# Moving six late conditioning groups out of the first expert table into the holes of the norms and of the recurrent output

**Profile.** How to read it: one execution, slowest core, us unless ns; L and a number is a source line. 1 busy time by engine, 2 the same in 40 slices (tenths; PEclk the granted TensorE clock), 3 DMA queues, 4 the chain that set the end, 5 groups by cost and what they waited for, 6 DMA issues and landing times.

```text
span 2079.8 us, 39848 instructions
## 1 busy us (share of the span) xinstructions
PE 2016.9 (97%) x14242; PEld 1778.7 (86%) x14242; DVE 1389.0 (67%) x2776; ACT 1251.4 (60%) x2232; POOL 833.3 (40%) x452
## 2 busy tenths in 40 slices
PE   6999899999999999999998979999999999999998
PEld 4778899999999977777778879999999997777776
DVE  3436569914555577777778564998466667877775
ACT  3544454445777767767764634555577777767674
POOL 1010037774666612223302410688577752222330
PEclk8999999999999999999999989999999999999999
DMA  9845447776656678888863534455644448888883
GB/s 348 285 156 179 152 133 246 245 249 238 212 202 215 211 264 297 291 308 289 300 215 122 165 124 163 140 184 184 211 160 153 161 156 288 295 302 300 300 290 114
DMA packets 125492, 459.92 MB, mean 221 GB/s; under 512 B 14016, under 2 KB 14544, under 8 KB 124352
## 3 DMA queue, kind: packets, MB, share of 16 engines
q1 hardware_dynamic: 102976, 377.14, 53.1%
q0 software_dynamic: 21504, 79.53, 10.4%
q10 hardware_dynamic: 896, 1.76, 0.2%
HBM read 449.93 MB, written 8.44 MB: 220 GB/s over the span
## 4 chain that ended last, share of the span: by engine, by line
PE 91%; DVE 4%; DMA 2%; ACT 2%; issue 1%; POOL 0%; SPq 0%; DVEq 0%; ACTq 0%
PE pu L1310 12%; PE pu L1315 12%; PE pm L1382 11%; PE pm L1384 11%; PE pm L1383 11%; PE pu L1311 11%; PE pu L1179 4%; PE pu L1181 4%; PE pu L1180 4%; PE pm L1345 3%; PE pm L1201 1%; PE pm L1646 1%; DMA arena<-in_ada 1%; DVE w_lo L1706 1%; DVE arena L2217 1%; DMA raw<-in_ada 1%
## 5 line engine op out<-in xcount | busy, mean ns | idle before, releaser
L755 ACT ACTIVATE w_hi<-raw 128x1024 fp32r<-128x1024 f32 x600 | 633.1, 1055 | 439.0 <-PE pm L1384 220.2
L1706 DVE TENSOR_TENSOR w_lo<-raw,w_hi 128x1024 fp32r<-128x1024 f32 x372 | 457.6, 1230 | 393.6 <-ACT w_hi L755 376.9
L1310 PE MATMUL pu<-hid_split,w_hi 128*128 128x256 f32 x2048 | 499.6, 285 | 0.0
L1311 PE MATMUL pu<-hid_split,w_hi 128*128 128x256 f32 x2048 | 491.8, 279 | 0.0
L1382 PE MATMUL pm<-w_hi,hid_split 128*128 128x512 f32 x1024 | 404.3, 395 | 2.8 <-DVE hid_split L1982 2.8
L1310 PEld LDWEIGHTS pu<-hid_split,w_hi 128*128 128x128 f32 x2048 | 385.7, 188 | 24.5 <-issue 24.5
L1384 PE MATMUL pm<-w_lo,hid_split 128*128 128x512 f32 x1024 | 402.3, 393 | 0.0
L1383 PE MATMUL pm<-w_hi,hid_split 128*128 128x512 f32 x1024 | 401.4, 392 | 0.0
L1311 PEld LDWEIGHTS pu<-hid_split,w_hi 128*128 128x128 f32 x2048 | 385.5, 188 | 0.0
L606 POOL TENSOR_TENSOR w_lo<-raw,w_hi 128x1024 fp32r<-128x1024 f32 x128 | 305.5, 2387 | 178.7 <-ACT w_hi L755 178.7
L578 POOL TENSOR_TENSOR w_lo<-raw,w_hi 128x1024 fp32r<-128x1024 f32 x104 | 249.3, 2398 | 190.7 <-ACT w_hi L755 190.7
(11 more groups left out here) (282 smaller groups left out, 2504.9 us busy)
## 6 DMA issues: line engine op xcount, KB each, us to landing
raw<-in_u_tab SPq DMA_DIRECT2D x256, 512.0 KB
raw<-in_v_tab SPq DMA_DIRECT2D x256, 512.0 KB
raw<-in_ada SPq DMA_DIRECT2D x80, 512.0 KB
raw<-in_wq SPq DMA_DIRECT2D x32, 512.0 KB
raw<-in_gla_in SPq DMA_DIRECT2D x24, 512.0 KB
raw<-in_rg_in SPq DMA_DIRECT2D x20, 512.0 KB
arena<-in_ada SPq DMA_DIRECT2D x8, 1024.0 KB, 16.6
arena<-in_gla_state POOLq DMA_DIRECT2D x8, 512.0 KB, 13.9
```

What stands on the lines that cost most here:

```text
L755: act.activation(w_hi[:, s2, :], raw[:, s4, :], ACT.Copy).then_inc(hi_done, 1)
L1310: mm(pu[:, s, 0:SEQ], w_hi[:, s % 2, kk * P:kk * P + P], hid_hi[:, kk, 0:SEQ], start=(kk == 0), stop=False)
L1311: mm(pu[:, s, 0:SEQ], w_hi[:, s % 2, kk * P:kk * P + P], hid_lo[:, kk, 0:SEQ], start=False, stop=False)
L1706: tt_(w_lo[:, s2 if l2 is None else l2, :], raw[:, s4, :], w_hi[:, s2, :].bitcast(F32), ALU.subtract).then_inc(lo_done, 1)
```

**Old kernel.**

| | before |
|---|---|
| time, median of 3 runs | 2082.8 us (2082.11 to 2084.62) |
| profiled execution's own time | 2081.56 us |
| its span | 2079.8 us |
| TensorE matmul busy | 2016.9 us (97%) |
| VectorE, ScalarE, GpSimd busy | 1389.0, 1251.4, 833.3 us |
| share of TensorE in the chain that ended last | 91% |
| DMA | 459.92 MB, mean 221 GB/s |

**Reference program.**

```python
cond = jax.nn.silu(c)
for i in range(DEPTH):
    mod = (cond @ p['ada_w'][i] + p['ada_b'][i]).astype(x.dtype).reshape(B, 6, D_MODEL)
    sh1, sc1, g1, sh2, sc2, g2 = [mod[:, j, None, :] for j in range(6)]
    hm = rms_norm(x, p['norm_mix_g'][i]) * (1 + sc1) + sh1
    ...
    x = x + g1 * mixed
    hm = rms_norm(x, p['norm_ffn_g'][i]) * (1 + sc2) + sh2
    x = x + g2 * peer_mixer(hm, p['peer_w_q'][i], p['peer_sub_keys'][i], p['peer_u'][i], p['peer_v'][i])
y = rms_norm(x, p['final_norm_g'])
```

**Change tried.** Groups 5 to 11 get buffers of their own in parts of the arena that are free at the time (`GAP_SLOTS`) and semaphores of their own. Groups 5 and 6 are summed after the square sums of the second norm, 8 and 9 after those of the third, 10 after the gates of the recurrent block, 11 after the square sums of the fourth; group 7 in one run before piece 8 of the first table. Their rows are turned in the projection that follows. The order of groups changes so that the gate of the first PEER is group 7 (`ADA_ORDER`). The first table of layer 0 goes back to the loops of layer 1. GpSimd issues the loads of the sample states one by one, after pieces 8 to 15 of the first projection. The square sums of the first norm stand between the sums of group 0, and the wait for the samples' low part moves behind the first conditioning piece of the first projection. ScalarE and VectorE get the matching copies and bias additions (cut here), and `mod_ready` waits follow the new order.

```diff
-EXP_AT = ((14, 32, 41), (15, 35, 47))
-TURN_AT = (23, 42)
...
+STATES_AFTER = 8
...
-ADA_BODIES = (8, 24, 40, 64, 80, 96, 112)
-ADA_AT = (0, 1, 3, 4, 6, 7, 9, 10)
-ADA_ROW, ADA_TURN, ADA_BIAS = (12, 14), (12, 14), 15
-ADA_FIRST = 5
-U0_ITEMS = []
-for _c in range(NKEY):
-    U0_ITEMS.append(("u", _c))
-    for _g, _b in enumerate(ADA_BODIES):
-        if _c - _b in ADA_AT:
-            U0_ITEMS.append(("ada", (ADA_FIRST + _g) * KD + ADA_AT.index(_c - _b)))
-U0_AT = {item: at for at, item in enumerate(U0_ITEMS)}
+ADA_ORDER = (1, 0, 2, 3, 4, 6, 7, 5, 8, 9, 10, 11)
+GAP_SLOTS = {5: (11520, 12544, 13568, 14592, 16640, 17664, 19200, 6912),
+             6: (0, 1024, 2048, 3072, 21376, 22400, 23424, 24448),
+             7: tuple(range(8192, 16384, D)), 8: tuple(range(21504, 29696, D)),
+             9: tuple(range(8640, 16832, D)), 10: tuple(range(21504, 29696, D)), 11: tuple(range(21504, 29696, D))}
+UV_ADA, UV_ADA_AT = 7, 8
...
+FIRST_SQUARES = {3: (0, 1, 2), 5: (3, 4, 5), 7: (6, 7)}
...
-        ada_acc, ada_turned = pm[:, 3, 0:2 * P], pm[:, 3, 2 * P:4 * P]
+        GAP_BANK = {5: 2, 6: 3, 7: 3, 8: 3, 9: 2, 10: 3, 11: 2}
+
+        def gap_slot(g, kk):
+
+            return area(GAP_SLOTS[g][kk], D)
+
+        def gap_acc(g):
+
+            return pm[:, GAP_BANK[g], 0:2 * P]
+
+        def gap_turned(g):
+
+            return pm[:, GAP_BANK[g], 2 * P:4 * P]
...
+            def gap_load(g, first, last):
+
+                for kk in range(first, last):
+                    sp_.dma_start(gap_slot(g, kk), ada[g * KD + kk]).then_inc(gap_in[g], 16)
...
+                if name == "wq0":
+                    sp_.wait_ge(st_out, 16 * NB)
+                    gap_load(6, 4, KD)
...
+                        if RING <= at - 4 < RING + 4:
+                            sp_.wait_ge(raw_used, 10 * KD)
+                            gap_load(10, 2 * (at - 4 - RING), 2 * (at - 4 - RING) + 2)
...
-                    if lay == 0:
-                        for at in range(RING, len(U0_ITEMS)):
-                            kind, c = U0_ITEMS[at - RING]
-                            if kind == "ada":
-                                sp_.wait_ge(raw_used, c + 1)
-                            else:
-                                u_freed(sp_, lay, c)
-                            kind, c = U0_ITEMS[at]
-                            src = ada[c] if kind == "ada" else u_tab[0, c]
-                            sp_.dma_start(raw[:, at % RING, :], src).then_inc(raw_full[at % RING], 16)
...
+                    if lay == 0:
+                        v_load(1, 11)
+                        for n in range(5):
+                            sp_.wait_ge(w_ready, 38 + 4 * n)
+                            gap_load(9, n, n + 1)
+                            v_four(11 + n)
...
+                        for n in range(5, KD):
+                            sp_.wait_ge(w_ready, 38 + 4 * n)
+                            gap_load(9, n, n + 1)
+                            v_four(11 + n)
+                        v_load(19, 23)
+                        for n in range(KD):
+                            sp_.wait_ge(w_ready, 88 + 4 * n)
+                            gap_load(8, n, n + 1)
+                            v_four(23 + n)
...
+                elif name in ("gla_out", "rg_out"):
+
+                    if name == "gla_out":
+                        sp_.wait_ge(ds_ready, NCH)
+                    for s in range(RING):
+                        if name == "gla_out":
+                            if s == 2:
+                                sp_.wait_ge(otr_ready, 5)
+                            gap_load(5 + s // 2, 4 * (s % 2) if s < 2 else 2 * (s - 2), 4 * (s % 2) + 4 if s < 2 else 2 * (s - 2) + 2)
+                        freed(sp_, name, s)
+                        sp_.dma_start(raw[:, s, :], srcs[name][RING + s]).then_inc(raw_full[s], 16)
+                        if name == "rg_out":
+                            if s == 0:
+                                sp_.wait_ge(raw_used, 11 * KD)
+                            gap_load(11, 2 * s, 2 * s + 2)
+                elif name == "wq0":
+                    for at in range(RING, total):
+                        freed(sp_, name, at - RING)
+                        sp_.dma_start(raw[:, at % RING, :], srcs[name][at]).then_inc(raw_full[at % RING], 16)
+                        if at >= 2 * RING:
+                            sp_.wait_ge(raw_used, 7 * KD)
+                            gap_load(7, at - 2 * RING, at - 2 * RING + 1)
...
+                pool.wait_ge(split_used, SPLIT["gla_in"] + STATES_AFTER + b)
                 pool.dma_start(s_in[:, b, :], gla_state[b]).then_inc(st_in, 16)
...
+            def gap_half(g, half):
+
+                ada_half(g, half, gap_acc(g))
+
+            def ada_step(c):
+
+                if UV_ADA_AT + 2 <= c < UV_ADA_AT + 4:
+                    gap_half(UV_ADA, c - UV_ADA_AT - 2)
+                if c == UV_ADA_AT + 6:
+                    ada_bias(UV_ADA, gap_turned(UV_ADA))
 
...
+            gap_half(8, 0)
...
+            def gap_sums(g):
+
+                pe.wait_ge(gap_in[g], 16 * KD)
+                for kk in range(KD):
+                    for part in range(4):
+                        last = mm(gap_acc(g)[32 * part:32 * part + NSEQ, :], cond[:, kk, :],
+                                  gap_slot(g, kk)[:, part * 256:part * 256 + 256],
+                                  start=(kk == 0), stop=(kk == KD - 1), skip_group_check=True)
+                    last.then_inc(raw_used, 1)
...
+                    if g == 0:
+                        for tile in FIRST_SQUARES.get(kk, ()):
+                            square_sum(0, tile)
...
+            def uv_ada():
+
+                pe.wait_ge(mod_ready, UV_ADA)
+                pe.wait_ge(s_evac, 9)
+                pe.wait_ge(hrep_done, 1)
+                gap_sums(UV_ADA)
...
+                        if first and s < 2 * len(gaps):
+                            ada_turn(gaps[s // 2], s % 2, gap_turned(gaps[s // 2]))
...
+                def u_four(first, last):
+                    with pe.Fori(first, last) as i:
+                        for s in range(4):
+                            u_early(i, s)
                 if lay == 0:
+                    u_four(0, UV_ADA_AT // 4)
+                    uv_ada()
+                    for c in range(UV_ADA_AT, UV_ADA_AT + 8):
+                        u_early(c // 4, c % 4)
+                        if UV_ADA_AT + 3 <= c < UV_ADA_AT + 5:
+                            ada_turn(UV_ADA, c - UV_ADA_AT - 3, gap_turned(UV_ADA))
+                    u_four(UV_ADA_AT // 4 + 2, 6)
...
-            for kk in range(KD):
-                square_sum(0, kk)
...
-            pe.wait_ge(smp_low, 1)
             for j in range(24):
                 for a in MIX_ADA[j]:
                     if a == 32:
                         pe.wait_ge(mod_ready, 3)
                     ada_chunk(a, *mix_load("ada", a), pu[:, ADA_BANK[a // KD], :])
+                if j == 0:
+                    pe.wait_ge(smp_low, 1)
...
+            pe.wait_ge(stn_ready, HEADS * NB)
+            pe.wait_ge(mod_ready, 5)
+            for g in (5, 6):
+                gap_sums(g)
             peer(0)
 
 
             pe.wait_ge(ones_set, 2)
             for kk in range(KD):
                 square_sum(2, kk)
+            pe.wait_ge(mod_ready, 8)
+            for g in (8, 9):
+                gap_sums(g)
...
+                    if c < 4:
+                        ada_turn(8 + c // 2, c % 2, gap_turned(8 + c // 2))
                 else:
+                    if c == 0:
+                        pe.wait_ge(mod_ready, 10)
                     rg_gate(c)
+            pe.wait_ge(gate_evac, 2 * RT)
+            gap_sums(10)
             pe.wait_ge(rg_side, 48)
             for o in range(KD):
...
+                if o < 2:
+                    ada_turn(10, o, gap_turned(10))
                 if o >= 2:
                     square_sum(3, o - 2)
             for kk in (KD - 2, KD - 1):
                 square_sum(3, kk)
+            pe.wait_ge(mod_ready, 11)
+            gap_sums(11)
             peer(1)
...
```

More of the change, by code:

```diff
@@ L47 @@
 PICKS = PH // 4 * TOPK
[L48 to L49 removed]
+EXP_AT = (15, 35, 47)
 W_SCALE = 32768.0
@@ new lines, in _ @@
+                    with sp_.Fori(1, POOL_LOWS // RING + 1) as i:
+                        for s in range(RING):
+                            sp_.wait_ge(lo_pool, i * RING + (lay * POOL_ALL - RING + s + 1))
+                            sp_.dma_start(raw[:, s, :], u_tab[lay, i * RING + s]).then_inc(raw_full[s], 16)
+                    for c in range(POOL_LOWS, EARLY):
+                        u_freed(sp_, lay, c)
+                        sp_.dma_start(raw[:, c % RING, :], u_tab[lay, c + RING]).then_inc(raw_full[c % RING], 16)
@@ new lines, in _, with v_four @@
+                    with sp_.Fori(1, LATE // RING) as i:
+                        for s in range(RING):
+                            sp_.wait_ge(lo_pool, i * 4 + (lay * POOL_ALL + POOL_LOWS + s - 3))
```

(119 more changed lines are left out.)

104 lines of the change are left out of this document (25 added, 79 removed).

**After the run.** Run time went down by 1.8%.

The changed kernel took 2046.38 us (median of 4 runs, 2042.23 to 2047.42) against 2083.71 us (2082.11 to 2085.03) for the kernel before, run beside it: a ratio of 0.9821, 95% interval 0.981 to 0.9833, or 37.3 us less. The profiled executions differ by 34.9 us (spans of 2079.8 and 2044.9 us), so the trace accounts for 2.4 us less than the medians: the profiled execution of the kernel before, 2081.56 us, was shorter than each of the four timed ones. With an interval wholly under 1 the change is clear of noise; it is 1.8% faster, where 2.1% was forecast.

A forecast was written before the change was run, and what follows sets the result against it. TensorE was taken to bound the first table stage. From 2082.8 us: 41 off for the table, 3 for the clock, 5 for the start, plus 3 for turns and 2 for a late load, gives 2038.8; forecast 2039 us, range 2030 to 2050.

The forecast's parts named there:

- the size of a group: Conditioning groups: half a group, 16 matmuls, takes 1.05 us in one run, so a group is about 2.1 us of TensorE.
- the term for the start: From 29 to 59 us: the sample states' 12 us of transfer leave, part of TensorE's idle time goes, 5 us less.
- The first table: First table stage, 311 to 729 us: only group seven stays there, so the stage falls by about 41 us.
- the 44 us between the layers: First table stage, 418 us against 374 us in the second layer: the seven strewn groups cost 44 us, 6.3 us each.
- group seven as one piece, about 3 us: First table: group seven stays as one piece, 2.1 us of TensorE, about 3 us with turns and switching.
- just fit: Holes of the second and third norms: TensorE busy 3.93 of 10 and 6.63 of 12 us; two groups, 4.2 us, fit.
- The holes: Where TensorE idles, six groups go: 3 us gained by the clock, 3 lost to turns, 2 to a late load.
- 3 us back by the clock: Holes: the groups keep the clock up, 0.75 and 0.88 there before; 1 us gained per hole, 3 us in all.
- The charge for the late half of group 6: Its load is requested when the hole opens, 2.1 MB beside a DMA already at 0.62: 2 us lost.
- The turns: Moved groups' turns stand in projections bounded by TensorE: 12 of 0.3 us, 3 us lost.

**Why the prediction was right in its time, and which terms were off.**

The forecast was 2039 us, range 2030 to 2050; measured were 2046.38 us, 37.3 us less than before where 44 had been summed. The direction and the place were right, the size of a group and the term for the start were not, and the table's was a little too large.

**The main cause.** TensorE's own time for conditioning sums strewn over the first table of layer 0 was the cost, and it is gone from there. In the kernel before, with the 56 weight loads of these groups left out but the sums kept, the kernel took 2083.83 us against 2082.06 us beside it, no gain; with one piece of eight left of each group's sums, the loads left out too and the softmax exponentials placed as in the changed kernel, it took 2045.97 us, the time of the changed kernel. With the sums cut the same way but the loads kept in the ring it took 2063.15 us: the whole gain needs the loads out of the ring as well, which the change also does and the forecast did not weigh. The 49 pieces of sums between the first and the second of these runs cost 37.1 us in the table, 0.757 us each. In one run without other work in between a piece takes 0.443 us (7.09 us for the 16 pieces of two groups). The timeline of the kernel before shows the rest at the seams:

```profile
345.21 1.11 PE L1315 MATMUL pu<-hid_split,w_lo 128*128 128x256 f32 x8
346.25 0.62 PE L1201 MATMUL pm<-raw,cond 128*9 128x256 f32 x8
346.80 0.39 PE L1310 MATMUL pu<-hid_split,w_hi 128*128 128x256 f32 x1
347.03 0.28 PE L1311 MATMUL pu<-hid_split,w_hi 128*128 128x256 f32 x1
...
348.79 1.11 PE L1315 MATMUL pu<-hid_split,w_lo 128*128 128x256 f32 x8
349.74 0.28 PE L1310 MATMUL pu<-hid_split,w_hi 128*128 128x256 f32 x1
349.86 0.27 PE L1311 MATMUL pu<-hid_split,w_hi 128*128 128x256 f32 x1
```

L1310, L1311 and L1315 are products of the table, L1201 is a conditioning piece. With one in between, the next table piece begins 1.59 us after the last eight matmuls began, without one 0.95 us; and its second matmul follows after 0.23 us instead of 0.12. That makes 0.75 us, the same as from the runs. The Trainium skill, "TensorEngine Tiling (Array Packing)", section Key Properties, states that "Mode switching requires drain: Changing tiling mode (not just tile) drains the TensorE"; the matmuls with 9 weight columns in four column groups and the full ones are such a pair, and 0.31 us more for a strewn piece than for one in a run agrees with it. The drain itself was not isolated here, and the two kinds of matmul differ in more than the mode: one of the 9-column kind leaves two records, one of the others a single one.

**The first table: forecast 41 us less, measured 38.3.** Right in kind. That the 44 us between the layers would go except for the one group was read from two stages with full TensorE, and it held. The step "group seven as one piece, about 3 us" failed in size: the stage is 6.1 us longer than that of layer 1 (405.2 and 399.1 us). The sums are 3.64 us, and ScalarE waits 4.4 us for the turn of the group's first half before it can take the second, which holds up the next table piece, so TensorE waits 1.6 us more for ScalarE and GpSimd. With one piece of eight left of this group's sums the stage was 3.0 us shorter. The last 0.9 us of the 6.1, with the two turns in them, were not taken apart.

**The size of a group: forecast 2.1 us, measured 3.64.** The step "half a group, 16 matmuls, takes 1.05 us" failed: each matmul of this type leaves two records in the trace, so 16 records were a quarter of a group. Two groups are 7.1 us and do not "just fit" in 5.4 to 6 us of idle time; that this cost next to nothing is the clock's doing, below.

**The holes: forecast 3 us back by the clock, 3 and 2 us lost to turns and a late load, 2 us lost in all; measured about the same.** For the stage with norm 2 the two traces show +0.3 us, with norm 3 +0.7, with the recurrent output and norm 4 +0.9, and +0.2 around the second table. That the sum agrees is partly luck, since a group is 1.7 times as long as was reckoned and single terms were off. In the hole of norm 3 the projection now begins 10.84 us after the square sums began instead of 9.41, 1.4 us later, and at least half of that comes back because it runs at once at full clock. Before the change, in the same place:

```profile
1094.00:1100.00 6.00, 0.90 (x4) 0.38 (x2) 4.85 (x9) 2.15 (x5) 2.97 (x5) 1.00 0.53 175
1100.00:1104.00 4.00, 3.74 (x15) 3.45 (x15) 4.00 (x11) 2.19 (x5) 0.40 (x1) 0.57 0.00 0
```

After 5.4 us of idle time the first 4 us of the projection had a clock of 0.57, mostly the lower of the two levels, 1.2 instead of 2.4 GHz. This execution was a lucky one here. The kernel before with the conditioning loads of its first table left out (and its softmax exponentials later) has the same code in this place and the same idle time, and its first 6 us of the projection are wholly at the lower level:

```profile
1101.00:1107.00 6.00, 6.00 (x23) 5.67 (x24) 4.68 (x12) 2.55 (x5) 0.08 (x1) 0.50 0.00 0
```

It took 56.9 us from the square sums to the first gate, where the lucky execution took 56.1 and the changed kernel 56.8; four more runs of the kernel before, changed only in its first table, took 56.8 to 57.0. Against these five nothing is lost at norm 3.

At norm 2, before the change and after it:

```profile
225.20:228.20 3.00, 3.00 (x12) 2.88 (x12) 3.00 (x9) 1.91 (x4) 0.00 (x0) 0.50 0.02 8
228.00:231.00 3.00, 3.00 (x28) 2.71 (x21) 2.96 (x8) 1.70 (x4) 0.00 (x0) 1.00 0.47 184
```

The Trainium skill, "TensorE: Matmul & The Clock Gate", Part 1, states that the clock has these two levels and falls to the lower when TensorE has been idle; the trace agrees, with 0.50 in the 3 us after the idle time of norm 2 before the change and 1.00 with the groups there.

That the groups are free in the holes is shown by the run with six of them, and the one in the table, cut to an eighth of their sums: the table stage became 3.0 us shorter, while the two norm stages with two groups each became 0.5 and 0.6 us longer and that with the other two stayed the same. (The stretch ahead of the scores was 1.9 us shorter too, but no group is summed there.) The charge for the late half of group 6 was too high: TensorE waited 0.37 us for it. The turns were charged at 3 us, though 12 of 0.3 are 3.6; no run shows what they cost. But the groups' loads fill the DMA to 0.98 at 381 GB/s from 190 to 217 us, and TensorE is idle for 1.2 us there.

**The start: forecast 5 us less, measured nothing.** The step that part of the idle time of the first 59 us goes with the sample states, and that these come back where the DMA has room, failed in its second half. Up to piece 3 of the first projection 4.4 us were gained, and from there to the scores 5.4 us lost. The DMA of that second stretch was at 0.78 and 263 GB/s with the states requested early; with them late it is at 0.85 and 301 GB/s, and TensorE is idle for 4.9 of 64 us instead of 0.4. With the states requested early again, alone, the kernel took 2045.74 us, the same, with 4.7 us more in the first part and 4.8 us less in the second. The 1 us more between the two traces is no loss: in five other runs of the kernel before, changed only inside its first table, the scores came after 118.9 to 121.3 us, and after 118.9 us with the change. By the two traces this is the largest miss, 6 us, and the first table the second, 2.7 us. The gain by the medians fell only 6.7 us short of the sum, because the traced execution of the kernel before was 2.2 us under its median.

**What to carry to other kernels.**

Small work of another matmul form in a stage where TensorE never waits costs its own time and the seams, here 0.757 us for a piece of 0.443; gather it in a run, or put it where TensorE waits for other engines, where even a little more than the idle time was repaid by the clock. Before a stage's difference of under 1 us is explained, look at the same stage in other executions of the same code. Before costing such work, count how many records one matmul leaves. A load that is moved out of a crowded stretch gains only if the stretch it goes to has room: compare DMA share and idle time of both before and after, and when a stage gets shorter, look for the side job, here a softmax, that the old length had covered.

**What the runs showed of the hardware that was not expected.**

Leaving out 22 us of TensorE work did not shorten the program: the changed kernel with one piece of eight left of the moved groups' sums took 2048.51 us against 2046.38 us. One part is the clock after the holes, 0.54 over 4 us; another is a second table that took 4.7 us longer with the same instructions, its first matmul of each triple at 400 ns on average against 394, for which no cause was found. And one bottleneck covered another: leaving out 29 MB of loads gave nothing in the first table with the sums in place and 16.6 us without them, so what this cut is worth depended wholly on the order of the cuts. The clock, too, was not the same with the same code: after the same 5.4 us of idle time at norm 3 it was 0.57 over the next 4 us in one execution of the kernel before and 0.50 over the next 6 in another, changed only in its first table, where the stage was 0.8 us longer.
